# GpSimd makes the low halves of the four V weight units

## The diff under test

GpSimd makes the low halves of the four V units, at the places in the list of steps where VectorE made them. A semaphore of its own counts them. Whoever waits for a low half (TensorE, and the loads into the raw buffers) waits for the semaphore of the engine that makes it. The high halves stay with ScalarE.

```diff
--- before.py
+++ after.py
...
@@ -455,17 +455,25 @@
                 act.wait_ge(S["hg_tr"], 2 * 3)
             act.activation(w_hi[SLOT[u]][:, c], raw[raw_of(u)][:, c], ACT.Copy).then_inc(S["cut_hi"], 1)
 
-        def cut_lo_unit(dve, u):
-
-            wait_landed(dve, u)
-            dve.wait_ge(S["cut_hi"], CUT[u] + 1)
+        def of_gpsimd(u):
+
+            return UNITS[u][0] == "V"
+
+        def lo_made(u):
+            n = sum(of_gpsimd(v) == of_gpsimd(u) for v in CUT_UNITS[:CUT[u] + 1])
+            return S["cut_lo_v" if of_gpsimd(u) else "cut_lo"], n
+
+        def cut_lo_unit(eng, u):
+
+            wait_landed(eng, u)
+            eng.wait_ge(S["cut_hi"], CUT[u] + 1)
             c = to_cut(u)
-            dve.tensor_tensor(w_lo[SLOT[u]][:, c], raw[raw_of(u)][:, c], w_hi[SLOT[u]][:, c].bitcast(F32),
-                              ALU.subtract).then_inc(S["cut_lo"], 1)
+            eng.tensor_tensor(w_lo[SLOT[u]][:, c], raw[raw_of(u)][:, c], w_hi[SLOT[u]][:, c].bitcast(F32),
+                              ALU.subtract).then_inc(lo_made(u)[0], 1)
 
         def wait_cut(pe, u):
             pe.wait_ge(S["cut_hi"], CUT[u] + 1)
-            pe.wait_ge(S["cut_lo"], CUT[u] + 1)
+            pe.wait_ge(*lo_made(u))
 
         block = ctx.enter_context(nc.Block())
 
@@ -528,7 +536,7 @@
                 if u >= U_WO:
                     sp.wait_ge(S["proj_done"], TOKENS_USED)
             elif before in CUT:
-                sp.wait_ge(S["cut_lo"], CUT[before] + 1)
+                sp.wait_ge(*lo_made(before))
             else:
                 sp.wait_ge(*unit_used(before))
             sp.dma_start(raw[raw_of(u)][:], a["w"][u]).then_inc(landed[raw_of(u)], 16)
@@ -648,7 +656,9 @@
             handlers = {"warm": warm, "xnorm": xnorm, "pack": pack, "group": group, "store_v": store_v, "store_k": store_k,
                         "sb_norm": sb_norm, "mem_in": mem_in, "memsplit": memsplit, "sample_values": sample_values, "hg_mix": hg_mix, "store_mem": store_mem}
             for what, *args in STEPS:
-                if what in handlers:
+                if what == "cut" and of_gpsimd(*args):
+                    cut_lo_unit(pool, *args)
+                elif what in handlers:
                     handlers[what](*args)
 
             def squares(phase):
@@ -1562,7 +1572,7 @@
                         "sb_scale": sb_scale, "hg_soft": hg_soft, "hg_log": hg_log, "hg_own": hg_own, "factor": factor,
                         "swish": swish, "state": state, "hg_mix": hg_mix}
             for what, *args in STEPS:
-                if what == "cut":
+                if what == "cut" and not of_gpsimd(*args):
                     cut_lo_unit(dve, *args)
                 elif what in handlers:
                     handlers[what](*args)
```

More of the change, by code:

```diff
@@ L389, in blocks @@
             return x.rearrange("p (n c) -> p n c", n=n)
-        names = ("landed_small landed_gains landed_mem landed_lvl lvl_made landed_state landed_sk cut_hi cut_lo proj_done proj_out "
+        names = ("landed_small landed_gains landed_mem landed_lvl lvl_made landed_state landed_sk cut_hi cut_lo cut_lo_v proj_done proj_out "
                  "normed m_sq m_acc m_sum m_ln m_r m_hi m_lo m_rt m_rtok mk_stored mv_stored "
@@ L401, in build @@
                  "mo_done mo_x f1_unit f1_t f1_u f2_unit f2_x fin dve_step "
-                 "k_stored v_stored s_stored y_stored hg_ko hg_kd2 hg_gg hg_gr hg_z0").split()
+                 "k_stored v_stored s_stored y_stored hg_ko hg_kd2 hg_gg hg_gr").split()
         S = {n: sem(n) for n in names}
```

## What the kernel has to compute

```python
h = rmsnorm(x, norm_mix)
proj = h @ w_in
q_sb, k_sb, v_sb, q_hg, f_hg, i_hg, g_hg = jnp.split(proj, SPLITS, axis=-1)
...
o_sb = rmsnorm(sb_fn(q_sb, k_sb, v_sb).reshape(bx, t, SB_WIDTH), sb_gain)
...
mix = jnp.concatenate([o_sb.astype(x.dtype), o_hg.astype(x.dtype)], axis=-1)
x = x + mix @ w_out
```

## Baseline

| | before |
|---|---|
| times, 2 runs | 488.29 and 513.77 us, median 501.03 us |
| profiled execution, its own time | 490.32 us |
| its span on the slowest core (core 3) | 488.5 us |
| span of the 8 cores | 482.3 to 488.5 us |
| granted TensorE clock of the 8 cores | 0.987 to 0.997 |
| TensorE busy (matmul) | 473.1 us, 97% |
| VectorE busy | 181.0 us, 37% |
| ScalarE busy | 181.0 us, 37% |
| GpSimd busy | 67.2 us, 14% |
| share of TensorE in the chain that ended last | 85% |

### Profiler output for the unedited kernel

The page is one execution under the profiler, slowest core; times in us unless marked ns, Lnnn a source line. Parts: engine busy times, 40 slices in busy tenths (PEclk is TensorE's granted clock), DMA queues, the critical chain, the costliest instruction groups (busy, mean ns, idle before and its releaser), DMA issues.

```text
span 488.5 us, 7786 instructions; the slowest of 8 cores (482.3 to 488.5 us)
## 1 busy us (share of the span) xinstructions
PE 473.1 (97%) x3304; PEld 436.9 (89%) x3304; DVE 181.0 (37%) x276; ACT 181.0 (37%) x327; POOL 67.2 (14%) x98
## 2 busy tenths in 40 slices
PE   7999999999999999999999997999999999999994
PEld 7998888698898899988887996997999999999994
DVE  2885100195588975273542484014300000001011
ACT  3982211466677674633332454132421111001011
POOL 0002100021212031300210211220311111000000
PEclk9899999999999999999999998899999999999999
DMA  7937121021311202431110337999998888888001
GB/s 202 314 117 235 45 89 43 25 74 56 111 47 41 87 2 90 111 146 44 44 35 9 101 124 215 312 321 319 330 311 296 266 261 271 269 270 288 22 1 48
DMA packets 21234, 73.19 MB, mean 150 GB/s; under 512 B 2496, under 2 KB 3584, under 8 KB 21200
## 3 DMA queue, kind: packets, MB, share of 16 engines
q1 hardware_dynamic: 19216, 65.98, 41.8%
q0 software_dynamic: 1984, 6.72, 4.6%
HBM read 69.90 MB, written 2.75 MB: 149 GB/s over the span
## 4 chain that ended last, share of the span: by engine, by line
PE 85%; DVE 6%; DMA 4%; ACT 3%; issue 1%; SPq 0%; DVEq 0%; ACTq 0%
PE PS L691 36%; PE PS L742 7%; PE PS L743 7%; PE PS L744 7%; PE PS L678 6%; PE PS L679 5%; PE PS L680 5%; DMA sbuf_raw<-w 2%; DMA sbuf_xs<-xT 2%; PE PS L737 2%; PE PS L913 1%; PE PS L925 1%; PE PS L824 1%; PE PS L842 1%; DVE sbuf_E L1430 1%
## 5 line engine op out<-in xcount | busy, mean ns | idle before, releaser
L691 PE MATMUL PS<-sbuf_hc,sbuf_raw 128*128 128x144 f32 x572 | 71.0, 286 | 0.1
L691 PEld LDWEIGHTS PS<-sbuf_hc,sbuf_raw 128*128 128x128 f32 x572 | 70.5, 190 | 0.3 <-ACT sbuf_hc L1108 0.3
L678 PE MATMUL PS<-sbuf_H,sbuf_w_hi 128*128 128x352 f32 (+1 forms) x192 | 64.1, 334 | 2.2 <-DVE sbuf_H L1382 2.1
L691 PE MATMUL PS<-sbuf_u,sbuf_raw 128*128 128x144 f32 x512 | 63.0, 286 | 0.0
L691 PEld LDWEIGHTS PS<-sbuf_u,sbuf_raw 128*128 128x128 f32 x512 | 62.9, 190 | 0.0
L679 PE MATMUL PS<-sbuf_H,sbuf_w_hi 128*128 128x352 f32 (+1 forms) x192 | 62.3, 324 | 0.0
L680 PE MATMUL PS<-sbuf_H,sbuf_w_lo 128*128 128x352 f32 (+1 forms) x192 | 62.2, 324 | 0.0
L1613 DVE TENSOR_TENSOR sbuf_yt<-PS,sbuf_Rc 128x144 f32<-128x144 f32 x8 | 2.5, 307 | 121.7 <-PE PS L691 121.7
L678 PEld LDWEIGHTS PS<-sbuf_H,sbuf_w_hi 128*128 128x128 f32 x192 | 36.6, 191 | 6.3 <-issue 4.5
L463 DVE TENSOR_TENSOR sbuf_w_lo<-sbuf_raw,sbuf_w_hi 128x1024 fp32r<-128x1024 f32 (+1 forms) x19 | 22.9, 1207 | 46.1 <-ACT sbuf_w_hi L456 46.1
L679 PEld LDWEIGHTS PS<-sbuf_H,sbuf_w_hi 128*128 128x128 f32 x192 | 36.7, 191 | 0.0
(11 more groups left out here) (262 smaller groups left out, 807.9 us busy)
## 6 DMA issues: line engine op xcount, KB each, us to landing
sbuf_raw<-w SPq DMA_DIRECT2D x116, 512.0 KB, 5.0
sbuf_xs<-xT SPq DMA_DIRECT2D x8, 520.0 KB, 12.1
sbuf_xm<-memT POOLq DMA_DIRECT2D x1, 1024.0 KB, 9.5
sbuf_h_own<-xT POOLq DMA_DIRECT2D x1, 576.0 KB, 6.5
sbuf_sk<-sk POOLq DMA_DIRECT2D x1, 512.0 KB, 8.5
sbuf_sv<-sv POOLq DMA_DIRECT2D x1, 512.0 KB, 9.4
sbuf_otok<-lvl POOLq DMA_DIRECT2D x1, 512.0 KB, 10.0
sbuf_cmk<-mkC POOLq DMA_DIRECT2D x1, 512.0 KB, 10.8
```

Source lines behind the costliest of these rows:

```text
L678: pe.matmul(out, w[0], x[0], start=first, stop=False)
L691: last = pe.matmul(out, raw[raw_of(u)][:, b * P:(b + 1) * P], x[:, first + n, :], start=first + n == 0, stop=first + n == (of or len(block ...
```

## A guess before measuring

The prediction took TensorE to bound the stretch, with slack on VectorE. Its terms, 0 for VectorE plus 0.3 us for the late fourth unit, carried to the end, gave 490 us, with a range of 486 to 503.

## On the chip

New time over old: 1.0132, so slower.

The changed kernel takes 496.91 us (median of 11 runs, 496.12 at the lowest) against 490.88 us for the kernel before, now over 10 runs. The ratio of the two is 1.0132, with a 95% interval of 1.0111 to 1.0153: 6.5 us slower (0.0132 x 490.88), which is less than 2% but clear of the spread. The profiled execution took 498.63 us, its span is 496.7 us, core 3 is again the slowest, and all eight cores are longer than before: 489.4 to 496.7 us against 482.3 to 488.5. The granted clock of core 3 fell from 0.987 to 0.979.

What follows compares the result with a forecast made beforehand.

Steps and rivals of the forecast that it cites:

- That TensorE bounds the stretch and VectorE's four low halves are worth nothing to it: Where the change acts: TensorE's matmuls run without gap; taking four times about 1.2 us from VectorE ends no TensorE wait.
- That a product of 128x1024 takes GpSimd 2.4 to 2.8 us: GpSimd's low halves: estimated from its 288- and 352-column products at 2.3 to 2.7 ns a column.
- That the fourth low half, due between 40.3 and 41.5, costs 0 to 0.5 us: Fourth V unit: TensorE wants it at 41.0, GpSimd ends it at 40.3 to 41.5; TensorE waits 0 to 0.5 us.
- That the loads that move back cost little: Fourth unit's load leaves 1.2 to 1.6 us later; GpSimd's own loads move back some 4 us, well ahead of use.
- The sum: 0 for VectorE plus 0.3 us, 490 us: Whole kernel: nothing gained from VectorE, 0.3 us lost to the late fourth unit, carried to the end; 490 us.
- no change as the likeliest case: Whole kernel: time within 2% of the kernel before, chance 0.92; faster by over 2% had 0.03.
- The strongest way to slower: V units: engines disturb each other, fourth low half ends near 51, TensorE stands 10 us, restarts at lower clock; about 501 us.
- the one in twenty given to all slower outcomes over 2%: Whole kernel: chance 0.05 that the change makes it slower by over 2%.
- The range of 486 to 503 us: Whole kernel: range around the predicted 490 us, also leaving room for the earlier spread of 488.29 to 513.77 us.

## Review

### Why the prediction was wrong

The main cause: GpSimd's two-operand products run at the same time as VectorE's two-operand additions to the sum of squares, and the two engines hold each other up. The last three additions took 8.00 us instead of 3.93, TensorE idled 4.64 us for the last of them (the matmuls that sum the squares up read it), and then worked at a granted clock of 0.50. With matmuls that nobody reads put into that idle time the clock stayed at 1.00, and the ratio to the kernel before fell from 1.0132 to 1.0078. With spare products on GpSimd, and every low half still made by VectorE, the kernel was slower by 1.76%; with memsets in their place it was unchanged (ratio 0.9993); with the three later products moved behind the sums, by an added wait, the changed kernel was back at 1.0011.

How the engines hold each other up is read from single times. GpSimd's second product ran from 33.35 to 35.75 (2.40 us; with VectorE idle beside them, in the run with the added wait, two took 2.35 and 2.41). An addition of VectorE began at 33.48; if it stood until 35.75 and then took its own 1.23 us, it ends at about 36.9, and the next one starts in the trace at 36.96. The third product began at 35.71 and took 3.34 us, to 39.05, about 0.9 us more than its own 2.4: it fits a wait for that addition, to within 0.3 us. The addition from 36.96, by the same sum, ends at 39.05 + 1.23 = 40.28; it ended at 40.15. So the times fit engines that take turns, where the instruction that began first runs at its full speed and the other stands, and not two that share and are both slowed. The Trainium skill, page "SBUF — State Buffer", section "Who interferes with whom", says that a VectorE instruction with two SBUF inputs contends with a GpSimd instruction that reads SBUF and not with one that only writes it. This case's runs agree on both halves: beside products the three additions took 7.91 us, and beside memsets, which only write, one addition took its 1.23 us and two low halves 2.35.

The trace of the kernel before held the sign already, further on, where GpSimd adds beside VectorE (timeline, 125 to 205 us):

```profile
174.80 0.28 DVE L1462 TENSOR_TENSOR sbuf_KO<-sbuf_lf,sbuf_z 128x128 f32<-128x128 f32 x1
...
188.89 0.93 POOL L584 TENSOR_TENSOR sbuf_z<-sbuf_z,sbuf_Rx 128x352 f32<-128x352 f32 x1 [8.00 <-ACT sbuf_z L1108]
...
188.91 1.06 DVE L1462 TENSOR_TENSOR sbuf_KO<-sbuf_lf,sbuf_z 128x128 f32<-128x128 f32 x1
```

The same VectorE instruction takes 1.06 us in place of 0.28 where it begins just behind an addition of GpSimd, which takes 0.93.

Point by point:

- *That TensorE bounds the stretch and VectorE's four low halves are worth nothing to it.* Right on core 3, where TensorE had no wait in that stretch for a less loaded VectorE to end. On four of the eight cores of the kernel before it waited 0.2 to 0.8 us for the last addition to the sum of squares. VectorE had slack over its span (37% busy) and almost none ahead of that matmul. What the low halves alone are worth there was not measured.
- *That a product of 128x1024 takes GpSimd 2.4 to 2.8 us.* Right for the two that began ahead of the addition beside them, 2.41 and 2.40 us; the two that began behind one took 3.34.
- *That the fourth low half, due between 40.3 and 41.5, costs 0 to 0.5 us.* The low half came at 42.36, and cost nothing, since TensorE was itself over 6 us late: the V tile began at 44.05. When the sums were freed of the overlap and the fourth low half came at 43.99, TensorE waited 0.8 us for it.
- *That the loads that move back cost little.* Right. The load that waits for the first low half left at 29.94 us instead of 28.68, and ScalarE began the fourth high half at 35.26 instead of 35.17. GpSimd's own loads moved back by 6.8 us and not by 4 (from 37.58 to 44.36), as they wait for the late matmul, and no wait of TensorE grew by it.
- *The sum: 0 for VectorE plus 0.3 us, 490 us, and no change as the likeliest case.* This is the step that failed. The zero for VectorE counted only what was taken from it. It left out what the work that stays on VectorE would take beside the new work of GpSimd. The sums of squares had little slack: the last one ended at 34.87, and the matmul that waits for it began at 35.52. The missing terms, 4.64 us of idle and 3.0 us of lower clock behind it, make 7.65 of the 8.2 us by which the span of core 3 grew; over all executions the kernel is 6.5 us slower. The 0.3 us for the late low half was not paid.
- *The strongest way to slower: the two engines disturb each other and GpSimd's low half takes 6 us, 501 us.* The disturbance was named, but within the one in twenty given to all slower outcomes over 2%, and on the wrong side: the price was looked for in GpSimd's product, which took 3.34 us at most, and fell mainly on VectorE's additions, in front of a matmul that the sum never looked at. The lower clock behind an idle of TensorE was right.
- *The range of 486 to 503 us* holds the 496.91 us measured, and the kernel stays within 2%; but it is 1.32% slower, with an interval clear of no change. The range reached that far for the disturbed case at 501 us and for the spread of the times before, and no sum led to 497; that it holds the result is luck.

### What to carry to other kernels

Moving work to an idle engine is not free for the engines that keep theirs: before a VectorE product is given to GpSimd, list what VectorE does in the same microseconds with two SBUF operands, and ask who waits for that. If one of those lies ahead of TensorE, place GpSimd's product behind it (here one added wait took the ratio from 1.0132 to 1.0011), or leave it where it was. Look for the sign in the trace of before: one instruction that takes longer in some places than in others, where another engine works. And price an idle of TensorE of some microseconds with some work behind it at half the clock: here, on core 3, 4.64 us of idle cost 3.0 us more.

### What the runs showed of the hardware that was not expected

- VectorE's additions of 128x1040 f32 took 1.23 us alone and up to 3.37 us beside GpSimd's products; GpSimd's product of 128x1024 took 2.4 us alone or when it began first, and 3.34 us when it began behind an addition. VectorE lost the more, in ratio and in time.
- The same holds for scalar_tensor_tensor: eight short ones of 128x144 took 4.50 us beside a product of GpSimd (2.45 us long, with the three later products moved behind the sums), and 2.32 us in the kernel before, with no product of GpSimd beside them.
- Nine memsets of GpSimd, 9.22 us in a row, slowed two-operand work of VectorE by nothing that can be seen (2.35 us for two low halves, 2.36 before).
